# Wide weight tiles: all 512-column matmuls of two units first, then all 256-column ones

### What is the reference?

```python
h = jnp.matmul(_rmsnorm_2(x, norm_g).astype(x.dtype), w_in).astype(jnp.float32)
...
h = jnp.matmul(_rmsnorm_2(x, norm_g).astype(x.dtype), w_in)
...
return x + jnp.matmul(y.astype(x.dtype), w_out)
```

### What was edited?

A wide tile now issues the sixteen 512-column matmuls of both units, and after them the sixteen 256-column matmuls of both units. The first half needs only `whi` of the second unit; `wlo` of the second unit is waited for before its 256-column matmuls. The first unit's slot is reported used after 24 of the tile's 32 matmuls (before: after 16), the second's after the last. Single wide units outside such tiles keep `mm_wide`.

```diff
         def mm_wide_tile(pe, base, i, per, k, bank, hl):
 
-            mm_wide(pe, (base + k) % RING, i * per + (base + k), bank, hl, 0, True, False)
-            return mm_wide(pe, (base + k + 1) % RING, i * per + (base + k + 1), bank, hl, UK, False, True)
+            both_parts = ps[:, bank, :].rearrange("p (b t) -> p b t", b=2)
+            pe.wait_ge(lo_done, i * per + (base + k + 1))
+            for u in range(2):
+                if u:
+                    pe.wait_ge(hi_done, i * per + (base + k + 2))
+                for n in range(UK):
+                    nc.tensor.matmul(both_parts, whi[(base + k + u) % RING][:, n, :], hl[:, :, UK * u + n, :],
+                                     start=u == 0 and n == 0, stop=False)
+            ins = None
+            for u in range(2):
+                if u:
+                    pe.wait_ge(lo_done, i * per + (base + k + 2))
+                for n in range(UK):
+                    ins = nc.tensor.matmul(ps[:, bank, 0:T], wlo[(base + k + u) % RING][:, n, :], hl[:, 0, UK * u + n, :],
+                                           start=False, stop=u == 1 and n == UK - 1)
+                ins.then_inc(unit_used, 1)
+            return ins
```

### Where does the old version spend its time?

The page is one execution under the profiler, slowest core; times in us unless marked ns, Lnnn a source line. Parts: engine busy times, 40 slices in busy tenths (PEclk is TensorE's granted clock), DMA queues, the critical chain, the costliest instruction groups (busy, mean ns, idle before and its releaser), DMA issues.

```text
span 2334.5 us, 60088 instructions
## 1 busy us (share of the span) xinstructions
PE 2276.2 (98%) x23364; PEld 1941.1 (83%) x23364; DVE 1225.4 (52%) x2450; ACT 1161.4 (50%) x1984; POOL 1356.2 (58%) x566
## 2 busy tenths in 40 slices
PE   6999999999999999999999999999999999999998
PEld 4787788777877888899999888888888888888887
DVE  2488778887782332466565455444444533333322
ACT  3244544544453433455454555555655555555554
POOL 1113223322232434478888878777778877787786
PEclk8999999999999999999999999999999999999999
DMA  9922112111211222267777545455555555555453
GB/s 389 382 93 73 37 64 69 65 50 51 69 65 59 91 91 99 100 234 242 266 250 243 183 166 176 168 169 177 171 171 178 182 170 171 180 170 173 170 182 142
DMA packets 101391, 360.75 MB, mean 155 GB/s; under 512 B 11200, under 2 KB 14784, under 8 KB 101216
## 3 DMA queue, kind: packets, MB, share of 16 engines
q1 hardware_dynamic: 100016, 356.89, 44.5%
q10 hardware_dynamic: 1200, 1.25, 0.2%
HBM read 356.00 MB, written 2.10 MB: 153 GB/s over the span
## 4 chain that ended last, share of the span: by engine, by line
PE 90%; DVE 2%; ACT 1%; issue 0%; DVEq 0%; ACTq 0%
PE ps L223 33%; PE ps L224 16%; PE ps L678 5%; PE ps L680 4%; PE ps L679 4%; PE ps L196 4%; PE ps L198 4%; PE ps L197 4%; PE ps L808 1%; PE ps L793 1%; PE ps L976 1%; PE ps L829 1%; PE ps L843 1%; PE ps L961 1%; PE ps L998 1%; PE ps L786 1%
## 5 line engine op out<-in xcount | busy, mean ns | idle before, releaser
L187 POOL TENSOR_TENSOR wlo<-raw,whi 128x1024 fp32r<-128x1024 f32 x555 | 1350.8, 2447 | 927.3 <-ACT whi L178 880.6
L223 PE MATMUL ps<-acts,whi 128*128 128x512 f32 x3072 | 1089.3, 399 | 0.0
L224 PE MATMUL ps<-acts,wlo 128*128 128x256 f32 x3072 | 856.4, 279 | 0.0
L178 ACT ACTIVATE whi<-raw 128x1024 fp32r<-128x1024 f32 x562 | 591.9, 1054 | 275.1 <-PE ps L224 137.8
L223 PEld LDWEIGHTS ps<-acts,whi 128*128 128x128 f32 x3072 | 577.0, 188 | 131.6 <-DVE acts L2802 0.2
L224 PEld LDWEIGHTS ps<-acts,wlo 128*128 128x128 f32 x3072 | 579.1, 189 | 0.9
L678 PE MATMUL ps<-acts,whi 128*128 128x512 f32 (+1 forms) x560 | 212.6, 380 | 1.1 <-DVE W L1558 0.9
L680 PE MATMUL ps<-acts,wlo 128*128 128x512 f32 (+1 forms) x560 | 190.7, 341 | 0.0
L679 PE MATMUL ps<-acts,whi 128*128 128x512 f32 (+1 forms) x560 | 190.5, 340 | 0.0
L196 PE MATMUL ps<-acts,whi 128*128 128x256 f32 (+1 forms) x576 | 181.7, 315 | 0.0
L198 PE MATMUL ps<-acts,wlo 128*128 128x256 f32 (+1 forms) x576 | 180.0, 312 | 0.0
(11 more groups left out here) (390 smaller groups left out, 3047.7 us busy)
## 6 DMA issues: line engine op xcount, KB each, us to landing
raw<-stream SPq DMA_DIRECT2D x564, 512.0 KB, 3.3
W<-stream SPq DMA_DIRECT2D x64, 512.0 KB, 9.1
graw<-stream SPq DMA_DIRECT2D x32, 512.0 KB, 4.6
W<-xT SPq DMA_DIRECT2D x4, 1024.0 KB, 9.3
XR<-xT SPq DMA_DIRECT2D x16, 128.0 KB, 5.5
outT<-XR SPq DMA_DIRECT2D x3, 512.0 KB, 3.6
cns<-consts SPq DMA_DIRECT2D x1, 928.0 KB, 11.2
cns<-consts SPq DMA_DIRECT2D x1, 896.0 KB, 7.1
```

The source lines that it names most:

```text
L178: nc.scalar.activation(high, raw[slot], ACT.Copy).then_inc(hi_done, 1)
L187: nc.gpsimd.tensor_tensor(wlo[slot], raw[slot], whi[slot].bitcast(F32), ALU.subtract).then_inc(lo_done, 1)
L223: nc.tensor.matmul(both_parts, whi[slot][:, k, :], hl[:, :, k0 + k, :], start=first and k == 0, stop=False)
L224: ins = nc.tensor.matmul(ps[:, bank, 0:T], wlo[slot][:, k, :], hl[:, 0, k0 + k, :], start=False, stop=last and k == UK - 1)
```

### What were the times without the change?

| what | value |
|---|---|
| time, median of 3 runs | 2337.59 us (2334.51 to 2338.37) |
| the profiled execution, its own time | 2336.39 us |
| span in its profile | 2334.5 us |
| TensorE busy | 2276.2 us, 98% of the span |
| TensorE on the chain that ended last | 90%; of it L223 33% and L224 16% of the span |
| L223, 512-column matmuls on `acts`, 3072 | mean 399 ns of one, overlapping its neighbours |
| L224, 256-column matmuls on `acts`, 3072 | mean 279 ns of one, overlapping its neighbours |
| L178, ScalarE writes `whi`, 562 | mean 1054 ns |
| L187, GpSimd writes `wlo`, 555 | mean 2447 ns |

### Did it help?

Change in run time: +0.12%.

| | before | changed |
|---|---|---|
| median of 22 runs each | 2336.4 us (2333.27 to 2340.74) | 2339.07 us (2335.54 to 2344.99) |
| ratio to before, 95% interval | | 1.0012 (1.0007 to 1.0018) |
| span of the profiled execution | 2334.5 us | 2336.3 us |
| GpSimd writes `wlo`, L187, x555 | 1350.8 us busy | 1351.0 us busy |

The changed kernel is slower by 0.12%, some 2.8 us by the ratio. That is clear of noise and small. The profile shows that it is the remainder of larger effects of either sign. First the parts of the profile after that answer to the rows of before.

A forecast was written before the change was run, and what follows sets the result against it. The prediction took TensorE to bound the kernel where the change acts. Its sum had only the matmul pace, some 2 us, and no new wait, for a forecast of 2339 us, range 2332 to 2351.

The forecast's parts named there:

- Pace of the matmuls: In 128 wide tiles, a grouped pair costs 347 ns against 346 alternating; 1 ns more per pair is 2 us.
- The strongest way to slower: Runs of 512-column matmuls at 232 ns over 2048 pairs add some 12 us, to 2350 us; slower overall had 0.28.
- Weights in time: Ring slots: a tile's first is free after 4.6 us instead of 2.8; some 3 us slack stay, no TensorE wait.
- The tightest place: Differential stage: ScalarE's exponentials, held behind a split, come up to 1.8 us later, four times, mostly covered by next tile.

### Why was the prediction right, and which step of it failed?

The prediction was 2339 us, most likely no clear difference, and 2339.07 us were measured, 0.12% over the kernel before (0.07 to 0.18%). The reasons given for it were right in part, and that the number fits so closely is luck in part. The prediction's sum had only the pace, some 2 us, and no new wait. What happened is that TensorE got 5.2 us of new waiting in the differential stage, because a VectorE instruction there now collides with GpSimd, while the change removes some 3.3 us elsewhere and its pace costs 1 us. The new wait and the gain, neither of which the sum had, cancel in large part. Besides, its 2339 us started from a median of 2337.59 us, and the kernel before has 2336.4 us in the comparison, so the rise was 2.7 us and not 1.4.

**Pace of the matmuls: right.** The prediction added the paces of 512-column and of 256-column matmuls in a row, 227 + 120 = 347 ns, and compared them with 346 ns for a pair of one of each in alternation, so a loss of about 1 ns a pair, 2 us in all. In the merge stage a period of two grouped tiles, 32 pairs, takes 257.00/15 = 17.13 us instead of 256.00/15 = 17.07, so 2 ns a pair and 1 us for that stage. In the causal heads grouped tiles cost nothing (15 heads took 360.59 us instead of 360.87). One reason is that alternating tiles have two paces there in the kernel before: sixteen pairs take 5.55 us from 1876.24 us on, but 5.66 from 1948.78 on, and the grouped tiles in the same two places take 5.60 and 5.57. So alternation does cost something in some tiles, which the prediction held not to be so, from one stretch of the merge stage. The strongest way to slower that was named, 512-column runs at 232 ns and 12 us more, didn't come: sixteen in a row take 3.65 us in a tile that follows another, 228 ns each.

**Weights in time: right.** A weight unit is split into a high part by ScalarE and a low part by GpSimd, and both go into a slot of a ring once TensorE is done with the slot's last unit. With the change the first slot of a tile comes free later, but the split that refills it was said to be ready some 3 us ahead of its tile. No wait of TensorE for a split shows among its waits in the changed kernel.

**The tightest place: named rightly, then judged wrongly.** The prediction pointed to the differential stage, where ScalarE's exponentials stand behind a split that the later slot holds, said that they come up to 1.8 us later, and held that most of it is covered by the next tile. The delay is 1.80 us, and by itself it would be covered whole, since 2.58 us were to spare. What the step left out is that VectorE's scaling of the softmax, which follows the exponentials, arrives later and meets GpSimd in its next weight split. It takes 2.57 us instead of 0.55, and TensorE waits 1.29 us in each of four heads. This is the main cause of the loss: with GpSimd made to pause until the scaling is done, and ScalarE as late as in the changed kernel, the kernel took 2331.44 us, a ratio of 0.9981 to the kernel before. With ScalarE's exponentials put ahead of the held split it took 2331.78 us (0.9978), and with the differential tiles alternating again 2331.78 us (0.9982). With only the differential tiles grouped it took 2341.39 us (1.0019).

**A gain that the prediction didn't have.** It found no cost in the kernel before that grouping could remove. There was one, of the same kind. In the first dilated and the first causal head of the kernel before, VectorE scales softmax probabilities, which TensorE then transposes, while GpSimd runs five splits without a gap. Timeline of the kernel before in the first dilated head, the scaling, the splits and the transposes that wait:

```profile
1381.32 4.18 DVE L2560 TENSOR_SCALAR V<-V 128x128 f32<-128x128 f32 x2
...
1373.43 11.92 POOL L187 TENSOR_TENSOR wlo<-raw,whi 128x1024 fp32r<-128x1024 f32 x5 [0.83 <-ACT whi L178]
...
1385.56 0.55 PE L2467 MATMUL ps<-cns,V 128*128 128x128 f32 x3 [1.69 <-DVE V L2560]
```

and the same place in the changed kernel:

```profile
1380.18 1.98 DVE L2575 TENSOR_SCALAR V<-V 128x128 f32<-128x128 f32 x2
...
1372.23 9.58 POOL L187 TENSOR_TENSOR wlo<-raw,whi 128x1024 fp32r<-128x1024 f32 x4 [0.82 <-ACT whi L178]
1382.73 2.50 POOL L187 TENSOR_TENSOR wlo<-raw,whi 128x1024 fp32r<-128x1024 f32 x1 [0.91 <-ACT whi L178]
...
1382.48 0.49 PE L2482 MATMUL ps<-cns,V 128*128 128x128 f32 x3
```

Before, the scaling ended at 1385.50 us, 0.15 after the splits (1373.43 + 11.92 = 1385.35). Now the slot for the fifth split comes later, GpSimd pauses after four, and the scaling is done at 1382.16, while TensorE is still at work. The first of its two instructions still lasts until the fourth split ends; the second meets none and takes 0.34 us instead of 2.45. The two heads became shorter by 1.90 and 1.44 us. That grouping outside the differential stage removes these waits is shown by the runs: with only the differential tiles grouped they are there, 2.7 us, and in the three runs with the other stages grouped they are not. That the pause of GpSimd is the reason is read from the trace and was not tried alone.

So the same later slot moves VectorE's scaling into GpSimd's splits in the four differential heads and out of them in two others, and the kernel's time hardly shows either.

### What carries over to other kernels?

When a buffer is released later, follow what the engine that waits for it does next in its own order, and then what that work will meet on other engines at its new time: a delay that fits into the slack can still push an instruction into a collision that doesn't. A time that hardly moves may be a sum of a loss and a gain; distances between the same matmuls in the two traces, stage by stage, tell them apart to some hundredths of a microsecond. Here the loss was removable by swapping two steps on ScalarE, which left the changed kernel 0.22% faster than the one before.

### What did the runs show of the hardware?

VectorE's scaling of data in SBUF waited for GpSimd even when it was only two columns wide. Such a block of 128x2 stands once in each differential head, and in all six profiles it started while GpSimd ran a split and ended 0.02 to 0.03 us after that split, whether it took 1.46 us (kernel before), 1.47 us (changed kernel) or 0.35 to 0.37 us (ScalarE's exponentials put ahead of the held split, so that it started some 0.33 us before the split's end). No run shows it without a split beside it. Where GpSimd ran splits without a gap, in the first dilated head of the kernel before, two scalings took 4.18 us. The first ended 0.09 us after one split and the second 0.16 us after the next, so each seems to have waited for the end of one.

The alternating pair has two paces at the same granted clock. In the second output projection, whose code is the same in all kernels, sixteen pairs took 1825.17 - 1819.62 = 5.55 us in the profile of before and 1825.33 - 1819.67 = 5.66 us in that of the changed kernel (starts of the first and of the seventeenth 512-column matmul; the clock was 1.00 in both). It held for the whole projection, 97.11 us against 95.45, and in all four variants that were run, each with some of its tiles grouped, it took 95.44 to 95.47. The kernel before shows both paces in its causal stage as well. What sets the pace stays open.
